# A three-layer block on one core: transposes issued earlier, layer-norm exits in two parts, weight units split inside the second attention

**Profiler page.** How to read it: one execution, slowest core, us unless ns; L and a number is a source line. 1 busy time by engine, 2 the same in 40 slices (tenths; PEclk the granted TensorE clock), 3 DMA queues, 4 the chain that set the end, 5 groups by cost and what they waited for, 6 DMA issues and landing times.

```text
span 1969.9 us, 25949 instructions
## 1 busy us (share of the span) xinstructions
PE 1827.3 (93%) x9518; PEld 1484.6 (75%) x9518; DVE 1299.5 (66%) x2457; ACT 778.9 (40%) x1253; POOL 38.4 (2%) x35
## 2 busy tenths in 40 slices
PE   7997989999999990999999999999899889999898
PEld 6785568888888860887888788789687768888786
DVE  4756846966886669435655786459785876766365
ACT  5226844432343361424421341335665253333211
POOL 0000000000000000000000000000132000000000
PEclk9999999999999995999999999999899989999999
DMA  6220003345554489333444665133100212222422
GB/s 201 96 97 21 1 3 103 129 140 165 160 160 148 147 245 132 123 103 115 148 155 139 211 231 196 63 107 108 43 1 33 64 65 96 96 96 97 159 97 75
DMA packets 99290, 225.02 MB, mean 114 GB/s; under 512 B 19168, under 2 KB 48480, under 8 KB 99184
## 3 DMA queue, kind: packets, MB, share of 16 engines
q1 hardware_dynamic: 52880, 165.76, 27.3%
q10 hardware_dynamic: 46304, 57.82, 9.5%
HBM read 202.68 MB, written 20.87 MB: 113 GB/s over the span
## 4 chain that ended last, share of the span: by engine, by line
PE 83%; DVE 9%; ACT 4%; issue 2%; DMA 1%; ACTq 1%; DVEq 0%; SPq 0%
PE PS L423 24%; PE PS L424 23%; PE PS L425 23%; PE PS L939 2%; PE PS L923 1%; PE PS L931 1%; DVE WL L1521 1%; DVE mx L1789 1%; PE PS L610 1%; DVE ST L1984 1%; PE PS L592 1%; PE PS L727 1%; PE PS L924 1%; PE PS L525 1%; PE PS L765 1%
## 5 line engine op out<-in xcount | busy, mean ns | idle before, releaser
L1521 DVE TENSOR_TENSOR WL<-raw,WH 128x1024 fp32r<-128x1024 f32 x228 | 277.2, 1221 | 317.8 <-ACT WH L1023 306.7
L1023 ACT CAST WH<-raw 128x1024 fp32r<-128x1024 f32 x228 | 237.3, 1046 | 534.1 <-PE PS L425 456.6
L423 PE MATMUL PS<-XH,WH 128*128 128x512 f32 x928 | 365.8, 394 | 2.2 <-DVE XL L1555 1.5
L425 PE MATMUL PS<-XH,WL 128*128 128x512 f32 x928 | 362.1, 390 | 0.0
L424 PE MATMUL PS<-XL,WH 128*128 128x512 f32 x928 | 361.9, 390 | 0.0
L423 PE MATMUL PS<-WH,AH 128*128 128x512 f32 x688 | 270.7, 394 | 5.4 <-DVE AL L2264 5.4
L425 PE MATMUL PS<-WH,AL 128*128 128x512 f32 x688 | 268.6, 390 | 0.0
L424 PE MATMUL PS<-WL,AH 128*128 128x512 f32 x688 | 268.5, 390 | 0.0
L423 PE MATMUL PS<-WH,XH 128*128 128x512 f32 (+2 forms) x512 | 200.4, 391 | 24.3 <-DVE XL L1588 10.4
L423 PEld LDWEIGHTS PS<-XH,WH 128*128 128x128 f32 x928 | 174.7, 188 | 41.3 <-issue 2.4
L425 PEld LDWEIGHTS PS<-XH,WL 128*128 128x128 f32 x928 | 174.6, 188 | 36.9
(11 more groups left out here) (353 smaller groups left out, 2500.0 us busy)
## 6 DMA issues: line engine op xcount, KB each, us to landing
raw<-units_dram SPq DMA_DIRECT2D x272, 512.0 KB, 3.3
ada_late<-ada_units_dram ACTq DMA_DIRECT2D x48, 512.0 KB, 3.6
wi_scratch<-WIe ACTq DMA_DIRECT2D x16, 512.0 KB, 2.9
ca_scratch<-CAr ACTq DMA_DIRECT2D x32, 256.0 KB, 3.5
WI<-wi_scratch SPq DMA_DIRECT2D x16, 512.0 KB, 8.4
CA<-ca_scratch SPq DMA_DIRECT2D x16, 512.0 KB, 4.8
Tm<-k_scratch SPq DMA_DIRECT2D x8, 512.0 KB, 17.8
bc<-bc_dram ACTq DMA_DIRECT2D x16, 160.0 KB, 2.2
```

Source lines behind the costliest of these rows:

```text
L423: pe.matmul(o, lh, rh, start=start, stop=False)
L425: return pe.matmul(o, ll, rh, start=False, stop=stop)
L1023: nc.scalar.copy(WH[:, (u + n) % SLOTS], raw[:, s]).then_inc(hi_done, 1)
L1521: v.tensor_tensor(WL[:, s], raw[:, (u + n) % 2], WH[:, s].bitcast(F32), ALU.subtract).then_inc(unit_ready, 1)
```

**Timings so far.**

| what | value |
|---|---|
| time, median of 3 | 1971.55 us |
| profiled execution: its own time / span | 1971.73 / 1969.9 us |
| mean granted TensorE clock | 0.968 |
| TensorE matmul busy | 1827.3 us (93%) |
| VectorE busy | 1299.5 us (66%) |
| ScalarE busy | 778.9 us (40%) |
| chain that ended last: PE, DVE, ACT | 83%, 9%, 4% |

**Computes.**

```python
def first_block(x, ...):                       # two layers
    h = x
    for i in range(2):
        u = rms_norm(h, norm_mix[i])
        mix = diff_attention(u, ...) if i == 0 else s5_layer(u, ...)   # s5 ends: val * sigmoid(gate), g @ w_glu
        h = h + mix                                                    # attention ends: o @ w_o
        h = h + squared_relu_mlp(rms_norm(h, norm_ffn[i]), w_up[i], w_down[i])
    return h

def second_block(x, ...):                      # one layer
    x = layer_norm(x)
    u, cq, ckv, kr = split(x * (1 + sc1) + sh1) @ w_in
    attn = attend_blocked(...)                 # "attention two": 8 heads, 768 keys
    conv = conformer_conv(u, ...)              # 31 taps along the tokens
    y = concatenate([conv, attn]) @ w_o + b_o
    x_mid = layer_norm(ALPHA * x + g1 * y, ln1_g, ln1_b)
    f = conv_ffn(x_mid * (1 + sc2) + sh2, ...) # w_up, 3 taps, silu(g) * val, w_down
    return layer_norm(ALPHA * x_mid + g2 * f, ln2_g, ln2_b)
```

**Patch.** Attention two: units 0 to 3 of the second output projection are split at steps 21, 23, 28 and 29 of the loop, its bias rows are loaded at steps 4, 7 and 10, and `merge` 0's row products and the scaling of `h` go into steps 23 and 25 to 28. Layer-norm exits 0 and 1 are cut: `aggregated` comes right after a tile's add, the rest one tile later; ScalarE now normalizes both column halves of tiles 0 to 2. The transposes of k 0 to 3 at these two exits go by token tile (`normed_turned`); those of the two mlp entries are issued ahead of the last half chunk of the projection before them, those of the first output projection one step earlier. `up2`'s first two tiles use other banks. The last tile of the output is written by column halves, and SyncE issues half of the stores.

```diff
+ROW_LOADS = (4, 7, 10)
+UNIT_HI = (21, 23, 28, 29)
...
 SyncE
+                for t in range(NT):
+                    for q in range(2):
+                        sp.wait_ge(fin_n, 2 * t + q + 1)
+                        sp.dma_start(ov[t, 1][:, 512 * q:512 * (q + 1)], h[64:P, t, 512 * q:512 * (q + 1)]).then_inc(done_out, 16)
...
 TensorE
-                def entry(ts, u0, layer_norm=None):
...
+                def entry_turned(ts, k, bank=4):
+                    if k >= 4:
+                        pe.wait_ge(ts.lo, ts.base + k - 3)
+                    for t in range(NT):
+                        m = pe.transpose(psum(bank + (ts.base + k) % 4)[:, t * P:(t + 1) * P], h[:, t, k * P:(k + 1) * P], ident[:, :])
+                    m.then_inc(ts.turned, 1)
+                def normed_turned(ts, layer_norm, bank):
+                    for t in range(NT):
+                        pe.wait_ge(norm_u, NT * layer_norm + t + 1)
+                        for k in range(4):
+                            m = pe.transpose(psum(bank + (ts.base + k) % 4)[:, t * P:(t + 1) * P], h[:, t, k * P:(k + 1) * P], ident[:, :])
+                            if t == NT - 1:
+                                m.then_inc(ts.turned, 1)
+                def entry(ts, u0, rows, rows_done, bank=4, f_bank=0):
...
+                            if k == 0:
+                                pe.wait_ge(rows, rows_done)
+                            entry_turned(ts, k + 4, bank)
...
 def o_ready(k):
-                    for n in range(k - 1, min(k + 1, KD)):
+                    for n in range(k if k > 2 else 1, min(k + 2, KD)):
                         o_turned(n)
...
+                pe.wait_ge(wo_add, 4)
+                for k in range(4):
+                    entry_turned(t_ffn0, k)
                 chunk_by_tile(UNITS["wo"] + 4, 4, 0, XH, XL)
...
+                pe.wait_ge(glu_add, 4)
+                pe.wait_ge(glu_sig, 2 * NT)
+                for k in range(4):
+                    entry_turned(t_ffn1, k)
                 chunk_by_tile(UNITS["glu"] + 12, 4, 0, XH, GL)
-                pe.wait_ge(glu_add, 8)
...
 ScalarE
                     nc.scalar.activation(h[:, t, 0:512], h[:, t, 0:512], ACT.Identity, scale=ss[:, t:t + 1], bias=nbias[:, t:t + 1]).then_inc(norm_u, 1)
+                    if t < NT - 1:
+                        nc.scalar.activation(h[:, t, 512:D], h[:, t, 512:D], ACT.Identity, scale=ss[:, t:t + 1], bias=nbias[:, t:t + 1])
...
-                hi(UNITS["wo2"], 4)
                 for n in range(NI + 2):
...
+                    if n in UNIT_HI:
+                        hi(UNITS["wo2"] + UNIT_HI.index(n))
...
 VectorE
                 def exit_tile(i, t):
-                    aggregated(i, t)
                     inverse_of_root(i, t)
...
+                    if t == NT - 1:
+                        v.tensor_scalar(h[:, t, 512:D], h[:, t, 512:D], mv[:, t, 0:1], ss[:, t:t + 1], ALU.subtract, ALU.mult).then_inc(ln_done, 1)
...
+                entry_lo(t_o, o_gain, 0, range(2))
                 o_scale(4)
-                entry_lo(t_o, o_gain, 0, range(1))
                 o_scale(5)
...
-                lo(UNITS["wo2"], 4)
...
+                    if n - 1 in UNIT_HI:
+                        lo(UNITS["wo2"] + UNIT_HI.index(n - 1))
+                    if n == 23:
+                        v.wait_ge(row1_in, 16 * 6)
+                        merge_rows(0, row1)
+                    elif 25 <= n < 29:
+                        order.after(merge_biased(n - 25))
...
                             v.tensor_tensor(h[:, t, cs], h[:, t, cs], U[:, t, cs], ALU.add).then_inc(m_add, 1)
+                            if c and not i and t:
+                                exit_tile(1, t - 1)
                             v.wait_ge(m_add, 8 * i + 4 * c + t + 1)
...
                             elif c:
-                                exit_tile(1, t)
+                                aggregated(1, t)
+                                if t == NT - 1:
+                                    exit_tile(1, t)
```

More of the change, by code:

```diff
@@ L293, in program @@
             Turn(n, i < 5) for i, n in enumerate((KD, KD, KD, KD, KD, KD, KD, QL // P, KVL // P, KVL // P, 4, KD)))
+        ov = out.rearrange("(c j t) d -> t j c d", t=NT, j=2)
         s_evicted = lambda b: b + 1 + max(0, b + 1 - NB // 2)
@@ L329, in program @@
         q_bank = (6, 7, 6)
+        up2_bank = lambda f, first: 4 + f if first and f < 2 else f
         g_bank = lambda k: 2 * (k % 2) + k // 2 % 2
@@ L406, in _ @@
                     unit(i)
+                for t in range(NT):
+                    for q in range(2):
+                        sp.wait_ge(fin_n, 2 * t + q + 1)
+                        sp.dma_start(ov[t, 1][:, 512 * q:512 * (q + 1)], h[64:P, t, 512 * q:512 * (q + 1)]).then_inc(done_out, 16)
+                sp.wait_ge(done_out, 16 * 16)
             @block.gpsimd
@@ L492, in entry @@
                                 pe.wait_ge(unit_ready, u0 + f + 1)
-                            m = three(psum(f), WH[:, (u0 + f) % SLOTS, w], WL[:, (u0 + f) % SLOTS, w], XH[:, k, :], XL[:, k, :], k == 0, k == KD - 1)
+                            m = three(psum(f_bank + f), WH[:, (u0 + f) % SLOTS, w], WL[:, (u0 + f) % SLOTS, w], XH[:, k, :], XL[:, k, :], k == 0, k == KD - 1)
                             if k == KD - 1:
@@ L496, in entry @@
                         if k + 4 < KD:
-                            turned(k + 4)
+                            if k == 0:
+                                pe.wait_ge(rows, rows_done)
+                            entry_turned(ts, k + 4, bank)
                 def feature_tile(u, s, bank, xh, xl, ts=None):
@@ L625, in mlp @@
                 def mlp(layer, u0):
-                    ts = t_ffn[layer]
-                    entry(ts, u0)
+                    rows = (wo_add, glu_add)[layer]
+                    pe.wait_ge(rows, 6)
+                    entry(t_ffn[layer], u0, rows, 8)
                     def beside(k):
@@ L690, in mlp @@
                     half(1)
-                pe.wait_ge(wo_add, 8)
                 mlp(0, UNITS["mlp0"])
@@ L797, in _ @@
                     token_chunk(UNITS["glu"] + 4 * c, 4 * (1 - c % 2), XH, GL, last=4 if c == 3 else None)
+                pe.wait_ge(glu_add, 4)
+                pe.wait_ge(glu_sig, 2 * NT)
+                for k in range(4):
+                    entry_turned(t_ffn1, k)
                 chunk_by_tile(UNITS["glu"] + 12, 4, 0, XH, GL)
-                pe.wait_ge(glu_add, 8)
                 mlp(1, UNITS["mlp1"])
                 pe.wait_ge(mod_evac, 2)
-                entry(t_x2, UNITS["conv_in"], 0)
+                normed_turned(t_x2, 0, 4)
+                entry(t_x2, UNITS["conv_in"], ln_done, 1)
                 for f in range(2, 8):
@@ L968, in _ @@
                 chunk_by_tile(UNITS["wo2"] + 4, 4, 4, XH, XL)
-                entry(t_f2, UNITS["up2"], 1)
+                normed_turned(t_f2, 1, 0)
+                entry(t_f2, UNITS["up2"], ln_done, 2, 0, 4)
+                pe.wait_ge(t_f2.scaled, t_f2.base + KD)
                 def up2(i, first=False):
@@ L997, in _, with rms @@
                         a.dma_start(g_mix[:, :, :], io["norm_mix_col"]).then_inc(wi_in[0], 16)
-                def rms(i, added=None, base=0, between=None, scratch=U, first=0, last=2 * NT):
+                def rms(i, added=None, base=0, scratch=U, first=0, last=2 * NT):
                     for n in range(first, last):
                         c, t = n // NT, n % NT
-                        if between and n == NT:
-                            between()
                         cs = slice(512 * c, 512 * (c + 1))
@@ L1243, in mlp @@
                     half(1)
-                rms(1, wo_add, between=lambda: hi(UNITS["mlp0"], 2), scratch=tmp, last=2 * NT - 1)
-                entry_hi(t_ffn[0], lambda k: g_ffn[:, 0, k:k + 1])
+                rms(1, wo_add, scratch=tmp, last=NT)
+                hi(UNITS["mlp0"], 1)
+                entry_hi(t_ffn[0], lambda k: g_ffn[:, 0, k:k + 1], ks=range(4))
+                hi(UNITS["mlp0"] + 1, 1)
+                rms(1, wo_add, scratch=tmp, first=NT, last=2 * NT - 1)
+                entry_hi(t_ffn[0], lambda k: g_ffn[:, 0, k:k + 1], ks=range(4, KD))
                 rms(1, wo_add, scratch=tmp, first=2 * NT - 1)
@@ L1322, in _ @@
                         nc.scalar.activation(tmp[:, t, :], psum(4 + t), ACT.Sigmoid).then_inc(glu_sig, 1)
-                    hi(UNITS["glu"] + 8 + 8 * c, 8 - 6 * c)
-                rms(3, glu_add, last=2 * NT - 1)
+                    hi(UNITS["glu"] + 8 + 8 * c, 8 - 7 * c)
+                rms(3, glu_add, last=NT)
+                entry_hi(t_ffn[1], lambda k: g_ffn[:, 1, k:k + 1], ks=range(4))
+                hi(UNITS["mlp1"] + 1, 1)
+                rms(3, glu_add, first=NT, last=2 * NT - 1)
                 def late_load(n):
@@ L1343, in _ @@
                     late_load(n)
-                entry_hi(t_ffn[1], lambda k: g_ffn[:, 1, k:k + 1])
```

(68 more changed lines are left out.)

**After the run.** Run time went down by 1.7%.

| | median us (lowest to highest) | runs |
|---|---|---|
| before | 1970.88 (1968.03 to 1971.94) | 4 |
| changed | 1938.24 (1932.74 to 1940.63) | 4 |

The ratio of changed to before is 0.9833, 95% interval 0.9806 to 0.9859: 32.6 us less.

The account below looks back on a forecast made before the run. TensorE was taken to bound the kernel, with only its waits to be won. The terms 8.5 - 1.5 + 11 + 0.5 + 3 + 5 + 0.6 summed to 27 us less, so 1944 us, expected range 1936 to 1954.

Parts of the forecast that it names:

- Attention two, 8.5 us gained less 1.5 lost in the loop: Start of attention two: splitting four weight units inside the loop frees about 8.5 us; the moved work costs 1 to 2 back.
- Merge, 11 us: Merge without row products and h scaling, exits one tile behind: last norm 9 to 10 us earlier, clock 1 to 2.
- Mixer's entry, 0.5 us gained: Before the mixer: turns by tile save 1.5 us, but ScalarE's second half of each row delays the last root; 0.5 left.
- Turns ahead of the two mlp entries, 3 us: Both mlp entries: earlier turns hide ScalarE and VectorE latency, less the turns themselves; 1.5 us each.
- First output projection, 5 us: First output projection: turns one step further ahead remove three waits of 1.5 us and some of the first, 3.5 us; 5.
- The end, 0.6 us: End of the kernel: the halved last tile and its stores on two queues give 0.6 us.
- The feared opposite: Clock near 0.5 for one more 49 us slice eats 25 us; with loop stalls 1972 to 1976 us; slower: chance 0.03.

**Why the prediction was right, and what its sum had wrong.**

The forecast was 1944 us, 27 less than before, in a range of 1936 to 1954; 1938.2 us were measured. The main cause of the outcome is that TensorE, busy for 93% of the time, stopped waiting at three places, each worth 6 to 10 us by itself: with the weight units split before the loop of attention two again the kernel took 1947.3 us, with the first output projection's turns (its transposes) back in their old order 1946.0 us, with the merge's row products and the scaling of h back out of the loop 1944.4 us, and with all three back 1962.4 us, which is 24.2 of the 32.6 us gained.

- *Attention two, 8.5 us gained less 1.5 lost in the loop.* The mechanism was right: the wait fell from 9.8 to 1.0 us. In the loop TensorE waits 1.8 us more, and matched matmul by matmul the loop lost 2.7 us. The place gained 10.1 us where 7 were forecast. What was left out is TensorE's clock: the first 32 matmuls behind the wait took 7.85 us before and 5.52 after (window, us, busy and count, granted clock, DMA share, GB/s; first before, then after):

```profile
1407.70:1415.55 7.85, 7.85 (x32) 0.67 0.09 38
```
```profile
1380.88:1386.40 5.52, 5.52 (x32) 1.00 0.00 1
```

  So 8.8 us of waiting and 2.3 us of slow clock, less 2.7 us, make 8.4 us; the other 1.7 us lie behind the loop, in code that the change leaves alone.
- *Merge, 11 us: the last norm 9 to 10 us earlier, and 1 to 2 us from the clock.* Measured 9.8, all of it the pause: from the last product of the merge's projection to the first of the up-projection, start to start, TensorE went from 18.9 to 9.1 us. The clock gave nothing: the first 5 us of the up-projection ran at a granted clock of 0.54 before and 0.59 after. The row products and the scaling account for 6.8 us and the exits in two parts, with turns by tile, for 2.7 (undone alone, each).
- *Mixer's entry, 0.5 us gained: 1.5 us by turning tile by tile, less the delay of the last root by ScalarE's second column half.* The place lost 1.3 us, but not by this step. The last root was delayed: VectorE stood idle 0.99 us for it, against 0.43 us in the kernel with both exits made whole again (a tile's whole exit right after its add). Yet the pause from the product before to the mixer's first, start to start, fell from 8.3 to 7.6 us, much as forecast. What was left out is again the clock: before, the mixer's first products ran at the full level, after at half (first before, then after):

```profile
1274.00:1278.50 4.50, 4.39 (x23) 1.00 0.00 0
```
```profile
1254.00:1258.50 4.50, 4.36 (x12) 0.50 0.00 0
```

  Over 20 us from the pause on, the granted clock is 0.91 before and with the exits whole again, and 0.83 in the changed kernel and in all five others that keep the cut exits. Before, TensorE idled 4.0 us, made its 16 turns and idled 0.6 us; after, it idled 2.7 us in two waits between the turns and then 2.3 us. With both exits whole again this entry came 1.4 us earlier, but the kernel took 1938.7 us, much the same as the changed one, since the same exits cost 2.7 us after the merge. That undid the cut, the turns by tile and the division between ScalarE and VectorE together, so which of them holds the clock down stays open.
- *Turns ahead of the two mlp entries, 3 us.* Measured 3.5 between the traces and 3.6 when undone alone (5.0 by the medians, in runs of 1940.3 to 1947.0 us).
- *First output projection, 5 us.* This is the term that was mis-sized most: 10.2 us. The three later waits went, with a transpose that had stood behind the last of them, for 5.1 us; the first wait fell from 3.5 to 0.7 us, which brought the first product 2.2 us nearer to the work before it; and behind it 6.7 of 14 us had run at the lower clock, none after, which is worth another 2.7 us. The forecast counted the three and a piece of the first, and no clock.
- *The end, 0.6 us.* Measured 0.7 between the traces; all four tiles of the output are written by halves, not the last alone, and no run undoes this part.

That the total came out within 6 us of the forecast is in part luck, for the errors cancel in part: the clock, left out behind the waits of attention two and of the first output projection, made them worth some 5 us more, and the merge, the mixer and the loop came out some 4 us worse.

The clock is named in the Trainium skill ("TensorE: Matmul & The Clock Gate", Part 1): a gate lets through half or all of the pulses by how busy the array has been. The trace agrees as to the levels: matmuls of 512 columns follow each other at 0.43 us in the half-clock stretch behind the first output projection's wait and at 0.23 us elsewhere. The forecast counted the slow clock at the merge only, 1 to 2 us, where it made no difference.

The feared opposite, another long stretch at half clock, did not come: the one in the scan, one slice of the page at 0.5, is there in both kernels.

**What to carry to other kernels.**

Where one engine is busy all the time, list its waits with their releasers, and price each wait together with the slow clock behind it: 8.8 us less waiting at one place freed 11.1 us, and 2.8 us less at another about 5. Only the part of the slow stretch in which the engine has work costs anything; half of the one around the longer wait fell in the wait itself. Work that stands in front of a wait (a weight split, a row product) can go into an earlier loop whose engine has a little time per step: four splits, two row products and four scalings of 1.2 us each, in 32 steps, cost 1.8 us of stalls, 2.7 us matmul by matmul. Cutting a tile's exit in two shortened the pause at both places, yet it paid only after the merge (2.7 us) and cost 1.4 us at the mixer through the clock behind the pause, so price such a part at each place by itself, from the products behind the pause and not from the pause alone.

**What the runs showed of the hardware.**

The clock behind a wait is not the same from kernel to kernel although the work is: the same first wait of 3.5 us brought 6.7 us at the lower clock before and 3.4 us in the kernel with the first output projection's transposes back in their old order. Nor does a shorter pause mean a shorter slow stretch: at the mixer's entry a pause of 7.6 us, start to start, left 20 us at 0.83 in six kernels, and pauses of 8.3 and 7.7 us, in the two kernels with whole exits, left them at 0.91. Code that the change does not touch shows it too. From 55 to 70 us of the span, before, changed kernel, and the kernel with whole exits:

```profile
55.00:70.00 15.00, 11.08 (x38) 0.77 0.32 106
```
```profile
55.00:70.00 15.00, 13.47 (x60) 1.00 0.39 134
```
```profile
55.00:70.00 15.00, 12.39 (x48) 0.89 0.31 106
```

Up to here the first two traces have come 3.6 us apart, and a place in the scan adds 2.2 us; neither belongs to the change. Differences of two single traces below some 4 us are therefore read place by place here, not from the spans. Why the clock held in that one execution stays open.
